# Attention bias laid out by the calling function: one load in place of a padded table, row-turning matmuls and mask additions

### What does this kernel compute?

```python
# q, k, v (B, H, L, dh), L = rows * GRID_W = 4 * 64; rpb (8 heads, 15, 31)
row_off = key_rows - r[:, None] + (WIN_ROWS - 1)
col_off = jnp.clip(cq[None, :] - cq[:, None], -(kw - 1), kw - 1) + (WIN_COLS - 1)
bias = rpb[:, row_off[:, None, :, None], col_off[None, :, None, :]]
s_win = jnp.einsum('bhrcd,bhrikd->bhrcik', qg, k_blk) * scale + bias[None]
s_win = jnp.where(col_ok[:, None, :], s_win, NEG_INF)      # 16 of 64 columns per query
s_ctx = jnp.einsum('bhrcd,bhnd->bhrcn', qg, k_ctx) * scale
p = jax.nn.softmax(jnp.concatenate([s_win, s_ctx], axis=-1), axis=-1)
```

### What was edited?

`kernel()` now makes a 128 x 8 x 6 x 64 array of the table and the mask, as the attention's addition reads it, and one DMA at chunk 4 of block 1 loads it. The pad tile with its load and store, the internal DRAM tensor, the load of the mask and the row-turning matrix, the sixteen loads, the six matmuls and the six mask additions go.

```diff
--- before.py
+++ after.py
@@ -121,21 +121,26 @@
     sel[0::32, 0] = 1
     sel[1::32, 1] = 1
     small = np.concatenate([ident] + cos + sin + [slots, stack, sel], 1)
-    cq = (np.arange(P) % GRID_W)[:, None]
-    ck = np.arange(GRID_W)[None, :]
-    start = np.clip(cq - 8, 0, GRID_W - 16)
-    flip = np.zeros((P, P))
-    flip[np.arange(P), (np.arange(P) // GRID_W) * GRID_W + GRID_W - 1 - np.arange(P) % GRID_W] = 1
-    window = np.where((ck >= start) & (ck < start + 16), 0.0, NEG)
-
     spread = np.concatenate([np.tile(ident[:, 32 * e:32 * e + 32], (1, 4)) for e in range(4)], 1)
     late = np.concatenate([spread, np.triu(np.ones((P, P)))], 1)
     f = lambda a: np.ascontiguousarray(a.astype(np.float32))
-    return {"decay": f(decay), "small": f(small), "window": f(np.concatenate([window, flip], 1)), "late": f(late)}
+    return {"decay": f(decay), "small": f(small), "late": f(late)}
+
+
+def window_bias(rpb):
+
+    cq = np.arange(P) % GRID_W
+    ck = np.arange(GRID_W)
+    start = np.clip(cq - 8, 0, GRID_W - 16)[:, None]
+    inside = (ck >= start) & (ck < start + 16)
+    row = 5 - (np.arange(P) // GRID_W)[:, None] + np.arange(6)[None, :]
+    col = np.clip(ck[None, :] - cq[:, None], -15, 15) + 15
+    taken = rpb[:, row[:, :, None], col[:, None, :]].transpose(1, 0, 2, 3)
+    return np.ascontiguousarray(np.where(inside[:, None, None, :], taken, np.float32(NEG)))
 
 
 def build(nc, x, c, ctx, c_ctx, w_mod, b_col, b_row, nm, nf, w_in, rpb, dec_f, dec_b, gn, w_out, w_router,
-          w_gate, w_up, w_down, fw, k_decay, k_small, k_window, k_late, out):
+          w_gate, w_up, w_down, fw, k_decay, k_small, k_late, out):
     es = ExitStack()
 
     def at(name, kib, shape, dt=F32):
@@ -182,9 +187,6 @@
     spread = at("spread", 181, [4, P])
     tri = at("tri", 183, [P])
     ropet = at("ropet", 184, [512])
-    window = at("window", 184, [GRID_W + P])
-    pad = at("pad", 185, [P])
-    bias_r = at("bias_r", 128, [8 * 6 * GRID_W])
     rt = at("rt", 184, [512])
     mrow = at("mrow", 186, [2, 512])
     decay = at("decay", 190, [2048])
@@ -246,7 +248,6 @@
     sel_b = rt[:, 196:212].bitcast(BF16).rearrange("p (t e) -> p t e", t=2)
 
     bank = [es.enter_context(nc.psum_tensor(f"bank{i}", [P, 512], F32)) for i in range(8)]
-    pad_dram = nc.dram_tensor("rpb_padded", (120, 128), F32, kind="Internal").ap()
 
     def sem(name):
         return es.enter_context(nc.semaphore(name))
@@ -256,8 +257,6 @@
     decay_in = sem("decay_in")
     late_in = sem("late_in")
     fw_in = sem("fw_in")
-    pad_in = sem("pad_in")
-    pad_out = sem("pad_out")
     bias_in = sem("bias_in")
     tok_in = [sem(f"tok_in{t}") for t in range(4)]
     ring_full = [sem(f"ring_full{i}") for i in range(12)]
@@ -271,7 +270,6 @@
     mod_mac = sem("mod_mac")
     mod_small, mod_add, a_ready = sem("mod_small"), sem("mod_add"), sem("a_ready")
     lg_act, lg_dve = sem("lg_act"), sem("lg_dve")
-    bias_pe, bias_ok = sem("bias_pe"), sem("bias_ok")
     u_aff, uh_ok, ul_ok = sem("u_aff"), sem("uh_ok"), sem("ul_ok")
     hi_split, lo_split, chunk_used, tile_done = sem("hi_split"), sem("lo_split"), sem("chunk_used"), sem("tile_done")
     ev_act, ev_dve, roped = sem("ev_act"), sem("ev_dve"), sem("roped")
@@ -462,7 +460,6 @@
                 sp.wait_ge(f_out, max(i, 1))
             sp.dma_start(out_v[t][:, cs], h2n[:, t, cs]).then_inc(out_done, 16)
         sp.wait_ge(out_done, 64)
-        sp.wait_ge(pad_out, 16)
 
 
     @block.tensor
@@ -621,7 +618,7 @@
         def turn_tokens(k):
 
             if k == 0:
-                pe.wait_ge(small_in, 16 * 11)
+                pe.wait_ge(small_in, 16 * 10)
                 pe.wait_ge(normed, 4)
             if k >= 4:
                 pe.wait_ge(xt_dve if k % 2 else xt_act, k // 2 - 1)
@@ -629,16 +626,8 @@
                 last = nc.tensor.transpose(bank[k % 4][:, P * t:P * t + P], xin[:, t, P * k:P * k + P], ident)
             last.then_inc(x_turned, 1)
 
-        def flip_bias(j):
-
-            if j == 0:
-                pe.wait_ge(bias_in, 16 * 16)
-            else:
-                pe.wait_ge(bias_ok, j)
-            mm(bank[6][:, :], window[:, GRID_W:], bias_r[:, 512 * j:512 * j + 512], start=True, stop=True).then_inc(bias_pe, 1)
-
         pe.wait_ge(c_act, 2)
-        pe.wait_ge(pool_init, 3)
+        pe.wait_ge(pool_init, 2)
         for i in range(MOD_BEFORE):
             for q in range(8):
                 mod_item(i, q)
@@ -698,8 +687,6 @@
                     mod_sums(MOD_SUMS[b, k])
                 if prev in kq_blocks and 4 <= k < 4 + tiles_of(prev):
                     turn_tile(prev, k - 4)
-                if b == 2 and 8 <= k < 14:
-                    flip_bias(k - 8)
                 if b in NA_BLOCKS:
                     g = NA_BLOCKS[b]
                     if 4 <= k < 12:
@@ -869,23 +856,19 @@
             act.dma_start(cin[:, i, :], src).then_inc(cond_in, 16)
         for t in range(4):
             act.dma_start(xin[:, t, :], (x_v if t < 2 else ctx_v)[t % 2]).then_inc(tok_in[t], 16)
-        act.wait_ge(pool_init, 1)
-        act.dma_start(pad[0:120, 48:79], rpb[0].rearrange("h r c -> (h r) c")).then_inc(pad_in, 16)
         loads = [(small[:, 0:706], k_small), (nmc[:, :], nm), (nfc[:, :], nf),
                  (gnc[:, :], gn), (bcol[:, :, :], b_col), (dec[:, 0, :], dec_f.partition_broadcast(P)),
-                 (dec[:, 1, :], dec_b.partition_broadcast(P)), (window[:, :], k_window),
+                 (dec[:, 1, :], dec_b.partition_broadcast(P)),
                  (wr[:, :, :].rearrange("p (j k) e -> p j (k e)", k=2),
                   w_router[0].rearrange("(j p k) e -> p j (k e)", p=P, k=2))]
         for dst, src in loads:
             act.dma_start(dst, src).then_inc(small_in, 16)
         for m in range(2):
             act.dma_start(mrow[0:P:32, m, :], b_row[m]).then_inc(small_in, 16)
-        act.wait_ge(pool_init, 2)
+        act.wait_ge(pool_init, 1)
         act.wait_ge(cond_in, 32)
         for i in range(2):
             a(csT[:, :, i], cin[:, i, :], ACT.Silu).then_inc(c_act, 1)
-        act.wait_ge(pad_in, 16)
-        act.dma_start(pad_dram, pad[0:120, :]).then_inc(pad_out, 16)
         for t in range(4):
             act.wait_ge(tok_in[t], 16)
             a(junk[:, :], xin[:, t, :], ACT.Square, accum_out=ss[:, t:t + 1]).then_inc(squares, 1)
@@ -944,15 +927,6 @@
                         act.wait_ge(ret_out, 4)
                 a(dst, bank[bank_of(b, t)][:, :], ACT.Copy).then_inc(ev_act, 1)
 
-        def load_bias(half, hh):
-
-            if half == 0 and hh == 0:
-                act.wait_ge(pad_out, 16)
-            src = bass.AP(pad_dram.tensor, pad_dram.offset + (15 * hh + 5 - half) * P,
-                          [[1, GRID_W], [P, 6], [1, GRID_W]])
-            dst = bias_r[64 * half:64 * half + 64, 384 * hh:384 * hh + 384].rearrange("p (s c) -> p s c", s=6)
-            act.dma_start(dst, src).then_inc(bias_in, 16)
-
         def query_tile(b, t):
             act.wait_ge(kq_turned, n_kq[b] + t + 1)
             src = bank[6 + (n_kq[b] + t) % 2][:, :].rearrange("p (h n) -> p h n", h=4)
@@ -1050,8 +1024,9 @@
                     ret_mixed(RET_BLOCKS[prev], 1)
                 if CHUNKS * b + k + AHEAD < CHUNKS * (NB + NO):
                     ahead(CHUNKS * b + k + AHEAD)
-                if b == 1:
-                    load_bias(k // 8, k % 8)
+                if b == 1 and k == 4:
+                    act.dma_start(bias[:, :, :, :].rearrange("p h s c -> p (h s c)"),
+                                  rpb.rearrange("p h s c -> p (h s c)")).then_inc(bias_in, 16)
                 if b == 3 and k == 1:
                     act.dma_start(decay[:, :], k_decay).then_inc(decay_in, 16)
                 if prev in kq_blocks and BLOCKS[prev][0][0] == "q" and 4 <= k < 6:
@@ -1157,7 +1132,7 @@
         for t in range(4):
             v.tensor_scalar(xin[:, t, :], xin[:, t, :], rs[:, t:t + 1], None, ALU.mult).then_inc(normed, 1)
 
-        dve.wait_ge(small_in, 16 * 11)
+        dve.wait_ge(small_in, 16 * 10)
         decs = dec[:, :, :].rearrange("p a b -> p (a b)")
         link(v.tensor_scalar(lg[:, 3, :], decs, -1.0, None, ALU.mult))
         v.tensor_tensor(lg[:, 0, :], lg[:, 3, :], decs, ALU.max).then_inc(lg_dve, 1)
@@ -1169,12 +1144,6 @@
             dve.wait_ge(x_turned, k + 1)
             v.tensor_copy(xnT[:, k, :], bank[k % 4][:, :]).then_inc(xt_dve, 1)
 
-
-        def mask_bias(j):
-            dve.wait_ge(bias_pe, j + 1)
-            bv = bias[:, :, :, :].rearrange("p h s c -> p (h s) c")
-            v.tensor_tensor(bv[:, 8 * j:8 * j + 8, :], bank[6][:, :].rearrange("p (s c) -> p s c", s=8),
-                            window[:, 0:GRID_W].unsqueeze(1).broadcast_to([P, 8, GRID_W]), ALU.add).then_inc(bias_ok, 1)
 
         def mod_part(i):
             dve.wait_ge(mod_item_used, 8 * i + 8)
@@ -1270,7 +1239,7 @@
             n = 8 * g + u
             hn, qt = 4 * g + u // 2, u % 2
             if n == 0:
-                dve.wait_ge(bias_ok, 6)
```

(8 more changed lines are left out.)

### What does the profiler show before the change?

One profiled execution on the slowest core, in us unless ns is written; L12 is line 12 of the kernel. 1 busy time (PEld: TensorE's weight loads), 2 busy tenths in 40 slices (PEclk: granted clock), 3 DMA queues, 4 the chain that ended last, 5 costly groups with the idle time before them and its releaser, 6 DMA issues.

```text
span 1773.1 us, 20259 instructions
## 1 busy us (share of the span) xinstructions
PE 1491.6 (84%) x7818; PEld 829.8 (47%) x7818; DVE 711.5 (40%) x1134; ACT 341.8 (19%) x591; POOL 99.1 (6%) x83
## 2 busy tenths in 40 slices
PE   2998999999999999998777788777887787877776
PEld 0557778877888777864122133211341232322112
DVE  1437677676767876653122032112211220321013
ACT  2433234233333345551000000000000000000001
POOL 0000000002340422000000000000000000000001
PEclk8999999999999999997887797778788877987787
DMA  9999656755746674578999999999999999999996
GB/s 340 381 363 267 240 193 240 277 195 201 250 166 235 208 269 149 191 308 312 420 416 416 417 419 416 415 418 419 415 416 419 418 416 415 419 417 416 417 420 253
DMA packets 155267, 593.24 MB, mean 335 GB/s; under 512 B 17838, under 2 KB 18214, under 8 KB 121390
## 3 DMA queue, kind: packets, MB, share of 16 engines
q1 hardware_dynamic: 144576, 580.95, 84.1%
q10 hardware_dynamic: 10606, 11.05, 2.1%
HBM read 589.80 MB, written 2.16 MB: 334 GB/s over the span
## 4 chain that ended last, share of the span: by engine, by line
PE 52%; DMA 33%; DVE 4%; SPq 4%; issue 2%; ACTq 2%; ACT 2%; POOL 0%; DVEq 0%; POOLq 0%
DMA ring_c<-in_w_up 10%; DMA ring<-in_w_up 10%; DMA ring_b<-in_w_down 8%; PE bank L530 7%; PE bank L532 7%; PE bank L531 7%; PE bank L849 5%; PE bank L784 4%; SPq L430 4%; PE bank L814 4%; DMA ring<-in_w_gate 2%; PE bank L526 2%; PE bank L835 2%; PE bank L528 2%; PE bank L527 2%; PE bank L775 2%
## 5 line engine op out<-in xcount | busy, mean ns | idle before, releaser
L814 PE MATMUL bank<-ring,xg 128*32 128x512 f32 x1536 | 243.7, 732 | 115.1 <-DMA ring<-in_w_gate 52.8
L1235 DVE TENSOR_TENSOR whl<-ring,whl 128x512 fp32r<-128x512 f32 x280 | 214.2, 769 | 150.8 <-ACT whl L916 150.0
L916 ACT ACTIVATE whl<-ring 128x512 fp32r<-128x512 f32 x280 | 176.3, 630 | 304.6 <-PE bank L532 237.2
L530 PE MATMUL bank<-whl,uh 128*128 128x512 f32 x512 | 209.8, 410 | 5.4 <-DVE vv L1262 1.7
L532 PE MATMUL bank<-whl,ul 128*128 128x512 f32 x512 | 200.3, 391 | 0.0
L531 PE MATMUL bank<-whl,uh 128*128 128x512 f32 x512 | 200.2, 391 | 0.0
L1531 DVE COPY gup<-bank 128x512 f32<-128x512 f32 x32 | 22.1, 691 | 440.8 <-PE bank L814 440.8
L814 PEld LDWEIGHTS bank<-ring,xg 128*32 128x32 f32 x1536 | 36.7, 117 | 289.3 <-DMA ring<-in_w_up 138.2
L1218 DVE SCALAR_TENSOR_TENSOR part<-ring,csT,part 128x1024 f32<-128x1024 f32 x120 | 160.4, 1336 | 0.1
L1125 ACT ACTIVATE gup<-bank 128x512 f32<-128x512 f32 x32 | 18.7, 597 | 635.4 <-PE bank L814 635.4
L784 PE MATMUL bank<-yy,gcur 128*128 128x512 f32 x256 | 122.6, 611 | 14.2 <-DVE yy L1542 14.2
(11 more groups left out here) (223 smaller groups left out, 1514.8 us busy)
## 6 DMA issues: line engine op xcount, KB each, us to landing
ring<-in_w_gate SPq DMA_DIRECT2D x128, 1024.0 KB, 20.6
ring<-in_w_mod SPq DMA_DIRECT2D x96, 1024.0 KB, 7.2
ring<-in_w_up SPq DMA_DIRECT2D x64, 1024.0 KB, 23.9
ring<-in_w_down SPq DMA_DIRECT2D x64, 1024.0 KB, 24.0
ring<-in_w_in SPq DMA_DIRECT2D x54, 1024.0 KB, 5.3
ring_b<-in_w_up SPq DMA_DIRECT2D x32, 1024.0 KB, 26.7
ring_c<-in_w_up SPq DMA_DIRECT2D x32, 1024.0 KB, 26.0
ring_b<-in_w_down SPq DMA_DIRECT2D x32, 1024.0 KB, 19.1
```

What stands on the lines that cost most here:

```text
L530: mm(ps, hi[:, k, cols], wh, start=k == 0, stop=False)
L814: last = mm(bank[2 * m + half][32 * quad:32 * quad + 32, :], xg[:, 2 * j + kk, CAP * ei:CAP * ei + CAP], w[:, kk, 512 * half:512 * half + ...
L916: a(whl[:, cidx % (AHEAD + 1), 0, :], slot_buf(slot[n])[:, 512 * (k % 4):512 * (k % 4) + 512], ACT.Copy).then_inc(hi_split, 1)
L1235: v.tensor_tensor(whl[:, cidx % (AHEAD + 1), 1, :], slot_buf(slot[n])[:, 512 * (k % 4):512 * (k % 4) + 512], whl[:, cidx % (AHEAD + 1), 0, ...
```

### How fast was the old version?

| what | value |
|---|---|
| median of 3 runs | 1775.41 us (1771.18 to 1778.32) |
| span of the profiled execution | 1773.1 us |
| TensorE busy | 1491.6 us (84%) |
| VectorE busy | 711.5 us (40%) |
| ScalarE busy | 341.8 us (19%) |
| moved by DMA | 593.24 MB, mean 335 GB/s |
| mean granted TensorE clock | 0.883 |

### Did it help?

The kernel now needs 0.59% less time.

The kernel with the change took 1764.91 us, median of 6 runs (1761.94 to 1766.21); the kernel before took 1776.61 us beside it, median of 6 (1771.18 to 1783.38). The ratio is 0.9941, interval 0.9926 to 0.9957: 10.5 us of 1776.6, with an interval of 8 to 13 us. Ratios here are the recorded estimates over all runs and not quotients of the medians; that quotient would be 0.9934, or 11.7 us, inside the same interval. The span of the profiled execution is 1762.6 us, as against 1773.1 us.

A forecast was written before the change was run, and what follows sets the result against it. It saw three bounds: DMA issues on ScalarE's queue, then weight loads, at the start; ScalarE's bias-row issues in block 1; TensorE in block 2. 2.5 + 6 + 5.2 = 13.7 us took 1775.4 to about 1762 us, between 1755 and 1769.

The forecast's parts named there:

- the start: Start, first matmul at 24.79 us: window load (2.50 us) and pad-load issue (about 0.7) go, an earlier matmul fills a hole; 2.5 us.
- block 1 of the projection: Block 1, 142.73 to 172.99 us: one 1.5 MB issue replaces sixteen bias-row issues holding 10 us of ScalarE's chain; 6 us.
- six matmuls in block 2: Block 2, bound by TensorE: six row-turning products of 0.86 us leave its path; 5.2 us.
- near what the DMA can deliver: Block 1 after the change: some 9.75 MB, about 24 us at 410 GB/s, becomes nearly its limit.
- The prediction's rival: Large bias load holds back block 1's weights, start stays tied to transfers; only 5.2 us remain, 1770 us; within 0.5%: 0.21.
- a hole in the transfers near 27 us: Start, 27 to 30 us: DMA moves 174 GB/s as weights wait for slots; an earlier first matmul fills it, 2.5 us.
- part of the wait may only move: Start: loads behind the two removed issues also queue for transfers, so part of the wait may stay; no size given.
- everything later only starts earlier: After block 2: later work depends on attention's and retention's results; the expert stage, bound by weight loads, only starts earlier.

### Why was the prediction right where it was, and which step failed?

The prediction was 1762 us, between 1755 and 1769, and faster by over 0.5% at 0.77; the kernel took 1764.91 us, 0.59% less than the kernel before (interval 0.43 to 0.74%, so 0.5% is not excluded). Its sum was 13.7 us in three terms: the start 2.5, block 1 of the projection 6, six matmuls in block 2 5.2. Two terms came, the first did not; without it the same sum would have given 1764 us.

**The main cause of the gain, block 1.** Sixteen loads of the bias table, one per chunk, each of 384 rows of 256 bytes, were issued by ScalarE between its weight splits. From the ninth on, four took 2.7 to 3.9 us to issue instead of 0.6, and the splits behind them, and TensorE with these, waited. Block 1 took 30.26 us before and 24.46 after. The prediction priced this at 6 us; it was 5.8. The kernel before with the sixteen loads alone replaced by one took 0.9966 of its time (0.9954 to 0.9977), 4 to 8 us less, with block 1 at 24.48 us and all matmuls and mask additions kept.

It was neither the bytes nor the number of issues. The changed kernel with its load cut into sixteen, of 64 rows of 1536 bytes each, issued every one in 0.47 to 0.53 us, kept block 1 at 24.47 us and took 1764.48 us. When the ninth issue began, four loads and about 0.3 MB were on their way in both kernels, but 1192 rows before and 193 with the long rows. So the form of the sixteen loads is the cause: many short rows. What exactly an issue waits for is not shown, and neither is whether the number of the rows, their length or their overlapping source decides.

The trace before also shows the transfers themselves at work on short rows: at a DMA share of 1.02 the core moved 277 GB/s from 146 to 150 us, and the changed kernel 369 GB/s at 1.03. The Trainium skill, in "DMA: Bandwidth & Descriptors", section Specifications, gives 512 B as the least transfer for full rate; the trace agrees in direction, with 256-byte rows at 277 GB/s. The rows of 1536 bytes are above that figure, and yet the kernel with these rows moved only 305 GB/s in the same window, at 1.05, so the runs do not show a step at 512 B. In the section "Issuing engines are not separate DMA queues" of the same page the Trainium skill calls the sequencer's time to start a DMA usually small relative to the DMA itself. Here 0.47 to 0.69 us agree with that, and 2.7 to 3.9 us, beside a median of 9.8 us to landing, do not.

**What bounds block 1 now.** The prediction let it end near what the DMA can deliver, 9.75 MB at 410 GB/s, 24 us. The size fits by chance. The 9.75 MB are what the windows from 142 to 174 us add up to, 32 us; in the 30.26 us of the block it was 307 GB/s, or 9.3 MB. And the DMA is not the bound: with sixteen loads of long rows it moved 328 GB/s in this block, as against 396 with one load, and the block still took 24.47 us. TensorE was busy for 23.6 us of it in both. The pace is that of an undisturbed chunk, 1.44 us, which the kernel before kept as well for its first chunks; sixteen make 23.0 us, and the rest lies at the two ends of the block. The margin is small: in the kernel with the long rows one split waited for its weights. The prediction's rival had two halves. That the one large load would hold the weights back cost no time: it landed 7.4 us after its issue, and no split of the block waited for weights. That the start would stay as it was came true.

**Block 2.** TensorE was its bound, as the prediction said, and six row-turning products of 0.86 us left its path: 5.2 us forecast, 64.44 to 59.16 us measured, 5.3 us. Six times 0.86 us make 5.16 of these, so the mask additions on VectorE were beside the path. With one load in place of the sixteen but the six products kept, the stretch was 64.5 us.

**The step that failed, the start.** The prediction took it that two issues fewer on ScalarE's queue (2.50 and 0.70 us) bring the first matmul forward, so that a hole in the transfers near 27 us fills: 2.5 us. The first matmul moved by 0.43 us, from 24.79 to 24.36. The first issue of the modulation's bias rows, the last but one of that queue's small loads, lasted longer instead, 6.97 us where it had lasted 4.18, and ended near 22 us in both. What ends it there is not shown. The prediction had named this ("part of the wait may only move") and then counted most of it. With the start's work put back into the changed kernel, the work that comes at 66.06 us came at 66.31, so by the trace the term was 0.25 us and not 2.5. The size of the term was not absurd for another change: with the activations ahead of the small loads, the first matmul came at 9.0 us and the hole filled, with 3.2 us gained at 63 us, in part perhaps by a higher granted clock (1.00 from 30 to 66 us, as against 0.81). Of these only 1.4 to 1.8 us were left when block 1 began, and the time of that kernel, 1761.86 us, does not stand clear of 1764.91.

**What lay behind.** The prediction said that everything later only starts earlier. The attention began 10.9 us earlier and the first product of the expert stage 13.0 (804.7 to 791.7 us, in the third fifth of the span), 2.1 more; one stretch before, from 420 to 460 us, was granted a clock of 0.96 where the other had 1.00, which can be part of it. The expert stage itself took 968.4 us before and 970.9 after, and 969.0 to 972.7 in the four kernels of the experiments, which do not differ there. So the spans differ by the 11.1 us of blocks 1 and 2, less 0.2 at the start, plus 2.1 behind the first score, less 2.5 in the expert stage: 10.5 us. The last two are the spread of stages that the change does not touch, and that they nearly cancel is luck.

### What carries over to other kernels?

In this kernel ScalarE both computed and issued DMAs, and it paid for each issue that had to wait, with all the work behind it. So read the durations of the issues one by one, because the first may take 0.7 us and the tenth 3.9. Here fewer and longer rows, laid out ahead, ended the waiting. And before counting a removed issue as time, ask what ends the issue behind it: where that ends at the same moment as before, nothing was gained.

### What was not expected of the hardware?

Sixteen small loads of long rows cost no more time than one: 0.47 to 0.53 us per issue, and block 1 at 24.47 and 24.46 us, though the core moved 328 GB/s in it with them and 396 GB/s with one load. With rows of 256 bytes the same sixteen issues were cheap up to the eighth, 0.58 to 0.69 us, and then took up to 3.86 us. And at the start the first issue of the modulation's bias rows ended between 22.0 and 22.3 us in five kernels, with two loads fewer ahead of it or not, and at 23.1 us with the activations moved.
